# Attention with the keys on the partitions: pairs of key tiles, sums on GpSimd, maxima in a pass of their own

## Chip, cores and metric

One Trainium2 chip, and the kernel runs on 1 of its cores. The metric is the device time of one execution in microseconds (us). Engines: TensorE (PE, its weight loads PEld), VectorE (DVE), ScalarE (ACT), GpSimd (POOL), SyncE (SP, which here only starts DMAs).

## The reference, cut to what matters

The program is one layer of an encoder: a norm and projection, a gated delta rule in chunks for four heads, attention for eight heads, an output projection, a mixture of experts. The change touches the attention alone:

```python
SEQ, Q_BLOCK = 2048, 128
ATT_HEADS, ATT_KV_HEADS, ATT_HEAD_DIM = 8, 2, 64
def one_block(q_blk):                      # 128 queries, all heads
    s = jnp.einsum('bqkgd,bskd->bkgqs', q_blk, k).astype(jnp.float32) * scale
    p = jax.nn.softmax(s, axis=-1).astype(v.dtype)
    return jnp.einsum('bkgqs,bskd->bqkgd', p, v)
```

All is float32 and every query sees all 2048 keys. Four query heads share one head of keys and values; such four are called a group below.

## The kernel before

The stages run one behind the other with a barrier between them: projections, `gated_delta`, `attention`, `mix_out`, routing, experts, `combine`. `attention` (L1216) first loads keys and values, turns the keys so that the 64 channels lie on partitions, and splits each float32 number into a first part (rounded to fp32r) and a rest. `kT` holds first and rest, `v_parts` holds for each key tile the values' first parts in 64 columns and their rests in the other 64.

Then it goes over 16 tiles of 128 queries and, in each, over 8 heads. Per head:

- PE computes the scores with queries on partitions: 4 banks of 512 keys, two matmuls each (`score`, L1372; the 128 rows of `qT_tile` hold a query's first part and its rest, so that both are multiplied at once).
- DVE takes the maximum of each bank (`peak_of`, L1462) and makes `minus_max` (L1467, L1468).
- ACT takes the exponential of each bank with that bias and sums the row in the same instruction (`exp_of`, L1531).
- PE turns the probabilities in 16 pieces of 128x128, so that keys come to the partitions (`turn`, L1386); ACT rounds them out of PSUM (`first_of`, L1539) and DVE makes the rest from PSUM (`rest_of`, L1473). Both write `probs_T`.
- PE multiplies them with `v_parts` for two heads at a time (`weigh`, L1397); ACT copies the result out (`copy_output`, L1548), PE adds the two halves and turns it back (`add_parts`, L1406), and DVE divides by the row's sum (`finish`, L1483 to L1488).

The order is written out by hand, the same pattern for each head: in `tile` of each engine, the scores of the next head stand between the turns and the products of this one. Every engine runs its own list, and they meet at semaphores that count (`Count`). GpSimd only starts one DMA per tile of queries (L1361). Its elementwise work is elsewhere: `gated_delta` gives it six products of 128x512 (L911 to L918) and fourteen of 128x256 (L932) for each chunk, and DVE works beside it there, with `T_f<-T_f,ident_c` (L1023) and `U_f<-ident_c,M_T_f` (L1031) as instructions whose two inputs are both in SBUF.

## Time and profile before

| | |
|---|---|
| time, median of 3 runs | 3559.93 us (3550.91, 3559.93, 3562.29) |
| the profiled execution: its own time, its span | 3554.65 us, 3553.1 us |
| mean granted TensorE clock over the span | 0.945 |
| PE, DVE, ACT, POOL busy over the span | 88%, 69%, 55%, 16% |
| attention, first exponential to last output tile | 1373.31 to 2227.76 us, 854.5 us |

A profile comes from one execution. Times in its rows are microseconds from the span's start unless they are means in ns. In a row of the timeline the first number is the start and the second how long the merged group lasted; two neighbours' starts give the spacing, which is what an engine really spends on an instruction, since successive ones overlap a little. The brackets at the end say how long the engine was idle before it and what released it.

### The profile page before, as it was taken

What the parts mean: (1) busy time and instruction counts of PE and PEld (TensorE: products, weight loads), DVE (VectorE), ACT (ScalarE), POOL (GpSimd) and SP (SyncE); (2) the same over time, 40 slices, a digit from 0 to 9 for tenths busy, and PEclk for the clock granted to TensorE, in tenths of its full rate; (3) what the DMA queues carried; (4) which work ended last, traced back from release to release, by engine and by line L of the source; (5) the groups of instructions that cost most, each with busy time, mean ns of one, the idle gap of its engine ahead of it and who ended that gap; (6) DMA issues with size and microseconds to landing.
All of it is one profiled execution on the core that took longest, in us unless ns stands there. A gap on an engine that the chain in (4) does not pass through costs nothing. (4 is left out here: it accounts for less than half of the span.)

```text
span 3553.1 us, 59184 instructions
## 1 busy us (share of the span) xinstructions
PE 3109.5 (88%) x19008; PEld 2653.0 (75%) x19008; DVE 2463.7 (69%) x3741; ACT 1970.3 (55%) x3444; POOL 558.6 (16%) x597
## 2 busy tenths in 40 slices
PE   7996999499999996999999999799189999999960
PEld 5774877398899895888888888688068888888850
DVE  4555655555555545888888888555379999999956
ACT  4443553244334434777777777222068888888843
POOL 1110000155555530000000000000311111101112
PEclk9998999699999998999999999899599999999985
DMA  4324122311122114000000000544376799968828
GB/s 145 111 90 145 60 72 77 97 60 59 59 68 80 59 39 111 13 15 18 12 15 18 12 9 7 184 177 159 109 274 236 268 360 397 346 239 328 310 105 308
DMA packets 283653, 466.71 MB, mean 131 GB/s; under 512 B 65413, under 2 KB 138117, under 8 KB 282522
## 3 DMA queue, kind: packets, MB, share of 16 engines
q1 hardware_dynamic: 256042, 375.76, 30.9%
q0 software_dynamic: 20736, 65.07, 5.1%
q10 hardware_dynamic: 6768, 24.64, 1.7%
q8 instruction: 44, 0.72, 0.1%
q14 instruction: 63, 0.52, 0.0%
HBM read 358.45 MB, written 107.00 MB: 131 GB/s over the span
## 5 line engine op out<-in xcount | busy, mean ns | idle before, releaser
L1462 DVE TENSOR_REDUCE row_max<-scores 128x1 f32<-128x512 f32 x512 | 350.9, 685 | 54.9 <-PE scores L1372 52.9
L1539 ACT ACTIVATE probs_T<-probs_turned 128x512 fp32r<-128x512 f32 x512 | 295.3, 613 | 163.4 <-PE probs_turned L1386 163.4
L1372 PE MATMUL scores<-kT,qT_tile 128*128 128x512 f32 x1024 | 357.5, 431 | 29.2 <-ACT probs L1531 27.8
L1473 DVE TENSOR_TENSOR probs_T<-probs_turned,probs_T 128x512 fp32r<-128x512 f32 x512 | 341.6, 684 | 35.2 <-ACT probs_T L1539 28.1
L1397 PE MATMUL pv<-probs_T,v_parts 128*128 128x256 f32 x2080 | 352.7, 292 | 0.1
L1531 ACT ACTIVATE probs<-scores,minus_max 128x512 f32<-128x512 f32 x512 | 344.5, 693 | 5.8 <-DVE minus_max L1468 5.8
L1386 PE MATMUL probs_turned<-ident_d,probs 128*128 128x128 f32 x2048 | 316.5, 277 | 7.2 <-DVE probs_T L1473 1.4
L1397 PEld LDWEIGHTS pv<-probs_T,v_parts 128*128 128x128 f32 x2080 | 293.6, 189 | 29.4 <-ACT o_by_channel L1548 10.7
L1386 PEld LDWEIGHTS probs_turned<-ident_d,probs 128*128 128x128 f32 x2048 | 239.1, 140 | 74.4 <-DVE probs_T L1473 39.2
L2240 DVE TENSOR_TENSOR w_piece_rest<-w_up_slots,w_piece_first 128x2048 fp32r<-128x2048 f32 x94 | 215.5, 2292 | 51.7 <-ACT w_piece_first L2161 51.7
L2161 ACT ACTIVATE w_piece_first<-w_gate_slots 128x2048 fp32r x94 | 180.9, 1924 | 123.3 <-issue 71.0
L2240 DVE TENSOR_TENSOR w_piece_rest<-w_down_slots,w_piece_first 128x2048 fp32r<-128x2048 f32 x94 | 215.0, 2288 | 20.6 <-ACT w_piece_first L2161 19.1
L2240 DVE TENSOR_TENSOR w_piece_rest<-w_gate_slots,w_piece_first 128x2048 fp32r<-128x2048 f32 x94 | 215.4, 2292 | 17.1 <-ACT w_piece_first L2161 14.4
L1372 PEld LDWEIGHTS scores<-kT,qT_tile 128*128 128x128 f32 x1024 | 156.6, 191 | 54.3 <-ACT probs L1531 51.7
L2161 ACT ACTIVATE w_piece_first<-w_down_slots 128x2048 fp32r x92 | 176.5, 1921 | 35.6 <-PE up_psum L2303 34.9
L2161 ACT ACTIVATE w_piece_first<-w_up_slots 128x2048 fp32r x94 | 180.1, 1916 | 0.0
L490 PE MATMUL proj_b<-x_first,w_first 128*128 128x512 f32 x384 | 156.8, 408 | 16.4 <-DVE x_rest L615 16.4
L1048 DVE TENSOR_TENSOR T_f<-T_f,bank_fb 128x256 f32<-128x256 f32 x80 | 33.7, 422 | 180.7 <-PE bank_fb L1144 124.9
L2303 PE MATMUL gate_psum<-w_piece_first,rows_T_first 128*128 128x512 f32 x376 | 151.9, 404 | 2.7 <-DVE rows_T_rest L2244 2.7
L2303 PE MATMUL down<-w_piece_first,hidden_T_first 128*128 128x512 f32 x376 | 151.3, 402 | 2.7 <-ACT y_block L2182 2.7
L490 PE MATMUL proj_b<-x_first,w_rest 128*128 128x512 f32 x384 | 152.7, 398 | 0.0
L490 PE MATMUL proj_b<-x_rest,w_first 128*128 128x512 f32 x384 | 152.6, 397 | 0.0
(454 smaller groups left out, 7598.7 us busy)
## 6 DMA issues: line engine op xcount, KB each, us to landing
w_gate_slots<-in_w_gate SPq DMA_DIRECT2D x32, 2048.0 KB, 13.2
w_up_slots<-in_w_up SPq DMA_DIRECT2D x32, 2048.0 KB, 16.0
w_down_slots<-in_w_down SPq DMA_DIRECT2D x32, 2048.0 KB, 9.9
scratch_y<-y_block ACTq DMA_DIRECT2D x47, 512.0 KB, 6.3
scratch_y<-zeros_g SPq DMA_DIRECT2D x17, 512.0 KB, 6.1
x_in<-in_x SPq DMA_DIRECT2D x16, 512.0 KB, 4.0
scratch_xT<-xT_tile POOLq DMA_DIRECT2D x16, 512.0 KB, 4.6
scratch_feat<-features SPq DMA_DIRECT2D x8, 1024.0 KB, 4.1
```

What stands on the lines that cost most here:

```text
L490: ins = pe.matmul(out, w[:, b % 2, k, :], x[:, k, c * 512:(c + 1) * 512], start=k == 0 and x is x_first and w is w_first, stop=k == KD - 1 ...
L1048: dve.tensor_tensor(x, x, change, ALU.subtract).then_inc(t_ready[d].sem, 1)
L1372: ins = pe.matmul(sc[:, c, :], qT[:, j, h, :], kT[:, h // GROUP, part, c * 512:(c + 1) * 512], start=part == 0, stop=part == 1)
L1386: ins = pe.transpose(tr[:, c % TB, q, :], prob[:, h % 2, (4 * c + q) * P:(4 * c + q + 1) * P], ident[:, :])
L1397: ins = pe.matmul(po[:, 0:2 * P], v_parts[:, t, 2 * m // GROUP, :], pT[:, m % 2, part, t, :, :].rearrange("p a b -> p (a b)"), start=t == ...
L1462: own.mark(dve.tensor_reduce(peak[:, h % 2, c:c + 1], sc[:, c, :], AX.X, ALU.max))
L1473: dve.tensor_tensor(part_of(h, 1, c), tr[:, c % TB, :, :], part_of(h, 0, c).bitcast(F32), ALU.subtract).then_inc(parts_ready.sem, 1)
L1531: act.activation(prob[:, h % 2, c * 512:(c + 1) * 512], sc[:, c, :], ACT.Exp, bias=bias[:, h % 2, 1:2], scale=SCALE, accum_out=row_sum[:, ...
L1539: act.activation(part_of(h, 0, c), tr[:, c % TB, :, :], ACT.Copy).then_inc(first_ready.sem, 1)
L2161: act.activation(w_first[:, place(b, j, x), :], src, ACT.Copy).then_inc(w_rounded, 1)
L2240: dve.tensor_tensor(w_rest[:, at_place, :], src, w_first[:, at_place, :].bitcast(F32), ALU.subtract).then_inc(ready.sem, 1)
L2303: ins = pe.matmul(out, x, w[:, at_place, cols:cols + 512], start=start and n == 0, stop=stop and n == 2)
```

## The change

One unit of work is now a tile of 128 queries with one group of four heads; there are 32 units, `Unit.u` from 0 to 31, each in 8 steps `s` of two key tiles (256 keys).

- **Scores with keys on partitions.** `score` multiplies a key tile with the queries of all four heads at once (512 columns): per key tile one matmul with the keys' first parts and one with their rests, whose 65th row of ones adds minus the maximum, held in the 65th row of `q_shift`. The probabilities come out turned, so the 16 turns per head are gone, and so is the second pass over PSUM.
- **Maxima in a pass of their own.** `sweep` computes scores a second time, queries on partitions and first parts of keys only, 1024 keys to a piece, 8 pieces per unit; DVE's `top_of` reduces each. The table in `sweeps` puts them half a unit ahead: steps 0 to 3 do the last four pieces of the next unit, steps 4 to 7 the first four of the one behind it. `turn_shift` and `set_shift` bring the result into `q_shift`, by way of the other group's bank of `pv`.
- **Exponential and first part.** ACT does both in instructions of 128x1024, the first from PSUM to `probs`, the second from `probs` to `probs_first`; DVE subtracts the two, both in SBUF now, into `probs_rest` (`rest_of`). `probs`, `probs_first` and `probs_rest` are rings of 4 steps.
- **Sums on GpSimd.** For each step GpSimd adds the two key tiles of `probs` (`pair`) and adds that to `key_sum` (`total`); `fold` lets PE sum `key_sum` over the partitions and turn the output back. ACT's exponential of step s waits for `pair` and `rest_of` of step s - 4.
- **Loading.** Keys and values come in one DMA each and the keys are doubled by ACT and DVE; the output tiles are stored from SP's queue.

The core of the diff:

```diff
+    S_RING, P_RING = 2, 4
+    LAG = 2
+    PIECES = 2 * GROUP
...
-        pT = sb("probs_T", [P, 2, 2, TILES, 2, P], F32R)
...
+        st = ps("scores_by_key", [P, S_RING, 2, 512])
+        mx = ps("scores_by_query", [P, 2, 512])
+        po = ps("pv", [P, 2, 512])
+        prob = sb("probs", [P, P_RING, 2, 512])
+        p_first, p_rest = sb("probs_first", [P, P_RING, 2, 512], F32R), sb("probs_rest", [P, P_RING, 2, 512], F32R)
+        pair_sum, key_sum = sb("pair_sum", [P, 3, 512]), sb("key_sum", [P, 2, 512])
...
+        def sweeps(un, s):
+            if un.first and s < PAIRS // 2:
+                return [(un.ahead(1), 2 * s), (un.ahead(1), 2 * s + 1)]
+            n, x = (1, s + PIECES // 2) if s < PAIRS // 2 else (2, s - PIECES // 2)
+            return [(un.ahead(n), x)] if un.has(n) else []
...
+                def pair(un, s):
+                    pool.wait_ge(*exped.now(un.u, s + 1))
+                    if s == 0 and un.has(-2):
+                        pool.wait_ge(*folded.now(un.ahead(-2).u))
+                    if s == 1 and un.has(-1):
+                        pool.wait_ge(*summed.last(un.u))
+                    out = pair_sum[:, s % 3, :] if s else key_sum[:, un.g, :]
+                    both = prob[:, s % P_RING, :, :]
+                    pool.tensor_tensor(out, both[:, 0, :], both[:, 1, :], ALU.add).then_inc(added.sem, 1)
+                def total(un, s):
+                    pool.wait_ge(*added.now(un.u, s + 1))
+                    if s > 1:
+                        pool.wait_ge(*summed.now(un.u, s - 1))
+                    acc = key_sum[:, un.g, :]
+                    pool.tensor_tensor(acc, acc, pair_sum[:, s % 3, :], ALU.add).then_inc(summed.sem, 1)
...
+                def tile(i, j):
+                    for un, s in steps(i, j):
+                        pair(un, s)
+                        if s > 1:
+                            total(un, s - 1)
+                        if s == PAIRS - 1:
+                            total(un, s)
...
-                def score(n, h, j, c, free):
-                    if free is not None:
-                        pe.wait_ge(exped.sem, free)
-                    for part in range(2):
-                        ins = pe.matmul(sc[:, c, :], qT[:, j, h, :], kT[:, h // GROUP, part, c * 512:(c + 1) * 512], start=part == 0, stop=part == 1)
+                def score(un, s):
+                    if s >= S_RING or un.has(-1):
+                        pe.wait_ge(*exped.now(un.u, s - S_RING + 1))
+                    for x in range(2):
+                        keys = slice((2 * s + x) * P, (2 * s + x + 1) * P)
+                        pe.matmul(st[:, s % S_RING, x, :], k_first[:, un.g, keys], flat(q_parts[:, un.j, group(un.g), :]), start=True, stop=False)
+                    if s == 0:
+                        pe.wait_ge(*shift_set.now(un.u))
+                    for x in range(2):
+                        keys = slice((2 * s + x) * P, (2 * s + x + 1) * P)
+                        ins = pe.matmul(st[:, s % S_RING, x, :], k_rest[:, un.g, keys], flat(q_shift[:, un.j, group(un.g), :]), start=False, stop=True)
                     ins.then_inc(scored.sem, 1)
...
+                def sweep(un, x):
+                    if x == 0:
+                        pe.wait_ge(*q_ready.now(un.u))
+                    if x or un.has(-1):
+                        pe.wait_ge(*peaked.now(un.u, x))
+                    h, half = un.g * GROUP + x // 2, x % 2
+                    for c in range(2):
+                        ins = pe.matmul(mx[:, c, :], q_parts[:, un.j, h, :], k_first[:, un.g, (2 * half + c) * 512:(2 * half + c + 1) * 512], start=True, stop=True)
+                    ins.then_inc(swept.sem, 1)
...
+                def weigh(un, s):
+                    pe.wait_ge(*rest_ready.now(un.u, s + 1))
+                    if s == 0 and un.has(2):
+                        pe.wait_ge(*q_ready.now(un.ahead(2).u))
+                    for x in range(2):
+                        kt, first, rest = 2 * s + x, p_first[:, s % P_RING, x, :], p_rest[:, s % P_RING, x, :]
+                        both = lambda: pe.matmul(po[:, un.g, :], v_both[:, kt, un.g, :], first, start=kt == 0, stop=kt == TILES - 1)
+                        if kt == 0:
+                            both()
+                        ins = pe.matmul(po[0:ATT_D, un.g, :], v_both[:, kt, un.g, 0:ATT_D], rest, start=False, stop=False)
+                        if kt:
+                            ins = both()
+                    ins.then_inc(weighed.sem, 1)
...
-                    for q in range(4):
-                        ins = pe.transpose(tr[:, c % TB, q, :], prob[:, h % 2, (4 * c + q) * P:(4 * c + q + 1) * P], ident[:, :])
-                    ins.then_inc(turned.sem, 1)
...
+                def fold(un):
+                    pe.wait_ge(*o_copied.now(un.u))
+                    pe.wait_ge(*summed.now(un.u))
+                    for h in range(GROUP):
+                        rows = slice(h * P, (h + 1) * P)
+                        pe.matmul(po[:, un.g, h * ATT_D:(h + 1) * ATT_D], o_turned[:, rows], two_idents[:, :], start=True, stop=True)
+                    for h in range(GROUP):
+                        rows, at_col = slice(h * P, (h + 1) * P), GROUP * ATT_D + h
+                        ins = pe.matmul(po[:, un.g, at_col:at_col + 1], key_sum[:, un.g, rows], ones[:, :], start=True, stop=True)
+                    ins.then_inc(folded.sem, 1)
+                def tile(i, j):
+                    for un, s in steps(i, j):
+                        score(un, s)
+                        todo = sweeps(un, s)
+                        if todo:
+                            sweep(*todo[0])
+                        if s == FOLD and un.has(-1):
+                            fold(un.ahead(-1))
+                        if s == SHIFT_TURN and un.has(1):
+                            if un.has(-1):
+                                pe.wait_ge(*finished.now(un.ahead(-1).u))
+                            turn_shift(un.ahead(1), 1 - un.g)
+                        e = earlier(un, s, LAG)
+                        if e:
+                            weigh(*e)
+                        if s == Q_TURN and un.has(3):
+                            pe.wait_ge(*shift_set.now(un.ahead(1).u))
+                            turn_queries(un.ahead(3), 1 - un.g)
+                        for x in todo[1:]:
+                            sweep(*x)
...
-                def rest_of(n, h, c):
-                    dve.wait_ge(*first_ready.now(n, c + 1))
-                    dve.tensor_tensor(part_of(h, 1, c), tr[:, c % TB, :, :], part_of(h, 0, c).bitcast(F32), ALU.subtract).then_inc(parts_ready.sem, 1)
...
+                def top_of(un, x):
+                    dve.wait_ge(*swept.now(un.u, x + 1))
+                    dve.tensor_reduce(peak[:, un.g, x // 2, x % 2:x % 2 + 1], flat(mx[:, :, :]), AX.X, ALU.max).then_inc(peaked.sem, 1)
+                def minus_max(un):
+                    dve.wait_ge(*peaked.now(un.u))
+                    if un.has(-1):
+                        dve.wait_ge(*shift_turned.last(un.u))
+                    dve.tensor_reduce(shift[:, :, HALF], peak[:, un.g, :, :], AX.X, ALU.max, negate=True).then_inc(shift_ready.sem, 1)
+                def rest_of(un, s):
+                    dve.wait_ge(*first_ready.now(un.u, s + 1))
+                    if s >= P_RING or un.has(-1):
+                        dve.wait_ge(*weighed.now(un.u, s - P_RING + 1))
+                    at_slot = lambda x: x[:, s % P_RING, :, :].rearrange("p a n -> p (a n)")
+                    dve.tensor_tensor(at_slot(p_rest), at_slot(prob), at_slot(p_first).bitcast(F32), ALU.subtract).then_inc(rest_ready.sem, 1)
...
-                def exp_of(n, h, j, c, free=None):
-                    act.wait_ge(*peak_ready.now(n))
-                    if free is not None:
-                        act.wait_ge(turned.sem, free)
-                    act.activation(prob[:, h % 2, c * 512:(c + 1) * 512], sc[:, c, :], ACT.Exp, bias=bias[:, h % 2, 1:2],
-                                   scale=SCALE, accum_out=row_sum[:, j, h, c:c + 1]).then_inc(exped.sem, 1)
...
+                def exp_of(un, s):
+                    act.wait_ge(*scored.now(un.u, s + 1))
+                    if s >= P_RING or un.has(-1):
+                        act.wait_ge(*rest_ready.now(un.u, s - P_RING + 1))
+                        act.wait_ge(*added.now(un.u, s - P_RING + 1))
+                    act.activation(pair_of(prob[:, s % P_RING, :, :]), pair_of(st[:, s % S_RING, :, :]), ACT.Exp, scale=SCALE).then_inc(exped.sem, 1)
+                def first_of(un, s):
+                    act.wait_ge(*exped.now(un.u, s + 1))
+                    if s >= P_RING or un.has(-1):
+                        act.wait_ge(*weighed.now(un.u, s - P_RING + 1))
+                    act.activation(pair_of(p_first[:, s % P_RING, :, :]), pair_of(prob[:, s % P_RING, :, :]), ACT.Copy).then_inc(first_ready.sem, 1)
```

GpSimd's list in the attention's loop. Before, the loop held one DMA start per tile:

```order
L1359 ISA
L1361 ISA
L1361 DMA scratch_o_att<-o_tile 128x512
L1357 REGISTER_ALU
L1357 COMPARE_AND_BRANCH
```

Now, at the end of one unit (step 7) and the start of the next:

```order
L1413 TENSOR_TENSOR pair_sum<-probs 128x512
L1420 TENSOR_TENSOR key_sum<-key_sum,pair_sum 128x512 x2
L1413 TENSOR_TENSOR key_sum<-probs 128x512
L1413 TENSOR_TENSOR pair_sum<-probs 128x512 x2
L1420 TENSOR_TENSOR key_sum<-key_sum,pair_sum 128x512
```

GpSimd gets 15 additions of 128x512 per unit, 8 of L1413 and 7 of L1420, where it had none.

VectorE's list within one head before (`row_max` and `probs_T` of 512 elements, the second reads `probs_turned` in PSUM):

```order
L1462 TENSOR_REDUCE row_max<-scores 128x1
L1473 TENSOR_TENSOR probs_T<-probs_turned,probs_T 128x4x128
L1461 REGISTER_ALU
L1462 TENSOR_REDUCE row_max<-scores 128x1
L115 REGISTER_ALU
L1467 TENSOR_REDUCE minus_max<-row_max 128x1
L115 REGISTER_ALU
L1468 TENSOR_SCALAR minus_max<-minus_max 128x1
L1473 TENSOR_TENSOR probs_T<-probs_turned,probs_T 128x4x128 x2
```

And now, at steps 3 and 4 of a unit:

```order
L1534 TENSOR_REDUCE row_max<-scores_by_query 128x1
L1557 RECIPROCAL over_sum<-pv 128x4
L1562 TENSOR_TENSOR o_tile<-pv,over_sum 128x256
L1548 TENSOR_TENSOR probs_rest<-probs,probs_first 128x1024
L1540 TENSOR_REDUCE minus_max<-row_max 128x4
L1534 TENSOR_REDUCE row_max<-scores_by_query 128x1
```

Each step has one reduction of 1024 elements from PSUM and one subtraction of 1024 with both inputs in SBUF.

TensorE's list for one step now (L1440 and L1445 are `score`, L1456 `sweep`, L1468 and L1465 `weigh` of two steps before):

```order
L1440 MATMUL scores_by_key<-q_parts,k_first 128x512 x2
L1445 MATMUL scores_by_key<-q_shift,k_rest 128x512 x2
L1456 MATMUL scores_by_query<-k_first,q_parts 128x512 x2
L1468 MATMUL pv<-probs_rest,v_both 64x512
L1465 MATMUL pv<-probs_first,v_both 128x512
L1468 MATMUL pv<-probs_rest,v_both 64x512
L1465 MATMUL pv<-probs_first,v_both 128x512
```

Ten matmuls of 512 columns per step, 80 per unit; the turns of L1386 are gone.

## Rows read from the trace of the kernel before

**Rows 1.** Windows, whole attention: us, busy per engine, granted clock, DMA share, GB/s.

```profile
1374.00:2218.00 844.00, 811.79 (x5468) 691.88 (x5468) 736.99 (x1492) 651.35 (x1627) 8.18 (x15) 1.00 0.06 15
```

**Rows 2.** Timeline, DVE, one instruction that comes once per two heads.

```profile
2004.45 0.15 DVE L1483 TENSOR_REDUCE over_sum<-row_sums 128x2 f32<-128x8 f32 x1
...
2017.70 0.15 DVE L1483 TENSOR_REDUCE over_sum<-row_sums 128x2 f32<-128x8 f32 x1
```

**Rows 3.** Groups of the attention: busy us, mean ns; idle before, releaser.

```profile
L1462 DVE TENSOR_REDUCE row_max<-scores 128x1 f32<-128x512 f32 x512 | 350.9, 685 | 54.9 <-PE scores L1372 52.9
L1539 ACT ACTIVATE probs_T<-probs_turned 128x512 fp32r<-128x512 f32 x512 | 295.3, 613 | 163.4 <-PE probs_turned L1386 163.4
L1372 PE MATMUL scores<-kT,qT_tile 128*128 128x512 f32 x1024 | 357.5, 431 | 29.2 <-ACT probs L1531 27.8
L1473 DVE TENSOR_TENSOR probs_T<-probs_turned,probs_T 128x512 fp32r<-128x512 f32 x512 | 341.6, 684 | 35.2 <-ACT probs_T L1539 28.1
...
L1531 ACT ACTIVATE probs<-scores,minus_max 128x512 f32<-128x512 f32 x512 | 344.5, 693 | 5.8 <-DVE minus_max L1468 5.8
L1386 PE MATMUL probs_turned<-ident_d,probs 128*128 128x128 f32 x2048 | 316.5, 277 | 7.2 <-DVE probs_T L1473 1.4
```

**Rows 4.** Timeline, two matmuls of 512 columns in a dense stretch of the projection.

```profile
562.16 0.39 PE L490 MATMUL proj_b<-x_rest,w_first 128*128 128x512 f32 x1
...
562.39 0.39 PE L490 MATMUL proj_b<-x_first,w_rest 128*128 128x512 f32 x1
```

**Rows 5.** Timeline, DVE: two instructions of 512 elements, four of 1024.

```profile
2003.26 1.28 DVE L1473 TENSOR_TENSOR probs_T<-probs_turned,probs_T 128x512 fp32r<-128x512 f32 x2
...
2237.96 4.63 DVE L1723 TENSOR_TENSOR w_out_rest<-w_out_sb,w_out_first 128x1024 fp32r<-128x1024 f32 x4 [4.34 <-DMA gdn_norm_rows<-in_gdn_norm_w]
```

**Rows 6.** Groups behind 1720 us, shapes apart: ACT at 1024 elements.

```profile
L1678 ACT ACTIVATE h_tile<-x_tile 128x1024 f32<-128x1024 f32 x15 | 16.0, 1063 | 9.9 <-DVE x_tile L1735 7.2 <-issue 2.7
```

**Rows 7.** Timeline, POOL in `gated_delta`: 128x512 products.

```profile
695.12 1.03 POOL L911 TENSOR_TENSOR k_tail_f<-k_tokens,scalars 128x512 f32<-128x512 f32 x1 [397.12 <-DVE scalars L994]
...
698.94 1.28 POOL L917 TENSOR_TENSOR k_grown_f<-k_channels,grow_f 128x512 f32<-128x512 f32 x1
700.18 1.27 POOL L918 TENSOR_TENSOR q_grown_f<-q_channels,grow_f 128x512 f32<-128x512 f32 x1
```

**Rows 8.** Timeline, POOL and DVE in `gated_delta`, DVE with two inputs in SBUF.

```profile
702.54 0.69 DVE L1023 TENSOR_TENSOR T_f<-T_f,ident_c 128x512 f32<-128x512 f32 x1
702.64 1.73 POOL L917 TENSOR_TENSOR k_grown_b<-k_channels,grow_b 128x512 f32<-128x512 f32 x1
...
704.31 1.27 POOL L918 TENSOR_TENSOR q_grown_b<-q_channels,grow_b 128x512 f32<-128x512 f32 x1
...
708.41 1.29 POOL L932 TENSOR_TENSOR M_T_b<-L_T_b,level_masks 128x256 f32<-128x256 f32 x1
...
709.66 1.17 POOL L932 TENSOR_TENSOR M_T_f<-L_T_f,level_masks 128x256 f32<-128x256 f32 x1
```

**Rows 9.** The same, in a later chunk.

```profile
744.67 1.30 DVE L1031 TENSOR_TENSOR U_f<-ident_c,M_T_f 128x512 f32<-128x512 f32 x1
744.70 0.72 POOL L932 TENSOR_TENSOR M_T_b<-L_T_b,level_masks 128x256 f32<-128x256 f32 x1
745.38 1.18 POOL L932 TENSOR_TENSOR M_T_f<-L_T_f,level_masks 128x256 f32<-128x256 f32 x1
...
746.52 1.17 POOL L932 TENSOR_TENSOR M_T_b<-L_T_b,level_masks 128x256 f32<-128x256 f32 x1
```

**Rows 10.** Timeline, start and end of the attention.

```profile
1353.11 3.68 PE L1279 MATMUL scores<-ident_d,k_in 128*128 128x128 f32 x16 [19.23 <-DMA v_in<-scratch_v]
...
1368.33 3.78 PE L1372 MATMUL scores<-kT,qT_tile 128*128 128x512 f32 x8 [1.42 <-DVE qT_tile L1478]
1369.58 0.69 DVE L1462 TENSOR_REDUCE row_max<-scores 128x1 f32<-128x512 f32 x1 [1.31 <-PE scores L1372]
...
1373.31 0.69 ACT L1531 ACTIVATE probs<-scores,minus_max 128x512 f32<-128x512 f32 x1 [5.77 <-DVE minus_max L1468]
...
2227.76 0.29 DVE L1488 TENSOR_TENSOR o_tile<-pv_folded,over_sum 128x128 f32<-128x128 f32 x1 [4.45 <-PE pv_folded L1406]
```

More of the change, by code:

```diff
@@ L1328, in attention @@
[L1328 to L1341 removed]
+                    dve.wait_ge(filled, 3)
@@ new lines, in attention, with __init__, ahead, has @@
+        class Unit:
+            def __init__(self, i, j, g):
+                self.i, self.j, self.g = i, j, g
+                self.t = i * 2 + j
+                self.u = self.t * 2 + g
+                self.first = isinstance(i, int) and self.u == 0
+            def ahead(self, n):
+                x = 2 * self.j + self.g + n
+                return Unit(self.i + x // 4, (x % 4) // 2, x % 2)
+            def has(self, n):
+                return not isinstance(self.i, int) or 0 <= self.u + n < UNITS
@@ new lines, in steps, with earlier @@
+        def steps(i, j):
+            for g in range(K):
+                for s in range(PAIRS):
+                    yield Unit(i, j, g), s
+        def earlier(un, s, n):
+            if s >= n:
+                return un, s - n
+            return (un.ahead(-1), s - n + PAIRS) if un.has(-1) else None
+        def sweeps(un, s):
[3 more added lines that the diff above has]
+            return [(un.ahead(n), x)] if un.has(n) else []
@@ L1343, in attention, with over_tiles @@
+        def over_tiles(eng, tile):
+            for j in range(2):
+                tile(0, j)
+            with eng.Fori(1, TILES // 2 - 1) as i:
+                for j in range(2):
+                    tile(i, j)
+            for j in range(2):
+                tile(TILES // 2 - 1, j)
+        START, END = Unit(0, 0, 0), Unit(TILES // 2 - 1, 1, 1)
         with nc.Block() as block:
@@ L1440, in _ @@
-                for b in range(2):
-                    if b:
-                        pe.wait_ge(*q_ready.now(0, b))
-                    turn_queries(0, 0, b)
-                pe.wait_ge(*q_ready.now(0))
-                for c in range(C):
-                    score(0, 0, 0, c, None)
-                pe.wait_ge(blank_set, 1)
-                rounds(pe, None, tile)
-                end = TILES * PAIRS
-                add_parts(end - 2)
-                pe.wait_ge(*parts_ready.last(TILES * H))
@@ L1456, in _ @@
+                turn_queries(START, 0)
+                turn_queries(START.ahead(1), 1)
+                for x in range(PIECES):
+                    sweep(START, x)
+                turn_queries(START.ahead(2), 0)
+                pe.wait_ge(*q_ready.now(1))
+                turn_shift(START, 1)
+                over_tiles(pe, tile)
+                for s in range(PAIRS - LAG, PAIRS):
+                    weigh(END, s)
+                fold(END)
             @block.vector
             def _(dve):
-                own = Chain(dve, own_dve, 2 * (H * (C + 1) + PAIRS * 2))
@@ new lines, in tile @@
+                def tile(i, j):
+                    for un, s in steps(i, j):
+                        e = earlier(un, s, 1)
+                        if e:
+                            rest_of(*e)
+                        if s == MINUS and un.has(1):
+                            minus_max(un.ahead(1))
+                        for x in sweeps(un, s):
+                            top_of(*x)
+                        if s == FINISH and un.has(-1):
+                            finish(un.ahead(-1))
+                        if s == Q_REST and un.has(-1) and un.has(2):
+                            rest_of_queries(un.ahead(2), un.g)
@@ new lines, in set_shift, with copy_output @@
+                def set_shift(un, bank):
+                    act.wait_ge(*shift_turned.now(un.u))
+                    act.activation(flat(q_shift[HALF:HALF + 1, un.j, group(un.g), :]), po[HALF:HALF + 1, bank, :], ACT.Copy).then_inc(shift_set.sem, 1)
+                def copy_output(un):
+                    act.wait_ge(*weighed.now(un.u))
+                    if un.has(-1):
+                        act.wait_ge(*folded.last(un.u))
+                    act.activation(o_turned[:, :], po[:, un.g, :], ACT.Copy).then_inc(o_copied.sem, 1)
@@ new lines, in tile @@
+                def tile(i, j):
+                    for un, s in steps(i, j):
+                        exp_of(un, s)
+                        first_of(un, s)
+                        if s == O_COPY and un.has(-1):
+                            copy_output(un.ahead(-1))
+                        if s == SHIFT_SET and un.has(1):
+                            set_shift(un.ahead(1), 1 - un.g)
+                        if s == Q_FIRST and un.has(3):
+                            first_of_queries(un.ahead(3), 1 - un.g)
```

314 lines of the change are left out of this document (109 added, 205 removed).

## The prediction

> **What bounds the attention now.** I read the windows first: between 1374 and 2218 us all the time is attention, at a granted clock of 1.00, and PE has 811.79 of 844 us busy, DVE 736.99, ACT 651.35, POOL 8.18 [rows 1]. PE's share is inflated, since its records include the pipeline's end, so the windows alone don't name the bound. The timeline gives the period: one instruction that comes once in two heads starts at 2004.45 and again at 2017.70 [rows 2], 13.25 us, so 26.5 us for four heads, which is one unit of the changed kernel. 32 such units are 848 us, against 854.5 us from the first exponential to the last output tile [rows 10]. The groups show no engine that never waits: DVE idles for scores and for ACT, ACT 163.4 us for the turned probabilities, PE for exponentials [rows 3]. It is a ring of handovers with every engine near 80 to 90%, and a rewrite that takes work from all of them can gain.
>
> **The four engines' own work per unit after the change.** *PE:* the dense spacing of a matmul of 512 columns is 0.23 us [rows 4]. 80 of them are 18.2 us; 4 turns of the shift, 4 of queries and 8 small matmuls of `fold` at some 0.12 us add 2.0, in all 20.2 us. *DVE:* two instructions of 512 take 1.28 us, so the spacing is 1.28 - 0.68 = 0.60; four of 1024 take 4.63, so with some 1.22 for one the spacing is 1.14 [rows 5]. 8 reductions and 8 subtractions are 18.2 us; maximum, reciprocal, output tile and the queries' rest add 1.5, in all 19.7 us. *ACT:* 1024 elements take 1.06 us [rows 6]. The copy waits for the exponential of its own step, so the two can't overlap: about 2.1 us a step, 16.8, plus 2.2 for output, queries and shift, 19.0 us. The accumulate reads go. *GpSimd:* 15 additions of 128x512. The nearest rows are its products with two full inputs, which start 1.24 us apart (698.94, 700.18) [rows 7]: 18.6 us. By these four numbers alone the stage would fall from 26.5 to some 21 or 22 us a unit.
>
> **What they cost each other.** The four numbers may not be put side by side, because two of the engines don't run beside one another. `rest_of` used to read one input from PSUM; it now reads two from SBUF. In `gated_delta` the trace has just that beside GpSimd. `U_f`, 128x512 and both inputs in SBUF, lasts 1.30 us where the same shape takes 0.68, and GpSimd's product of 128x256 that began with it ran its normal 0.68 to the next start; the following one then needs 1.14 us to the next start (745.38 to 746.52) instead of 0.68 [rows 9]. They take turns. Beside `T_f`, GpSimd's 128x512 product needs 1.67 us (702.64 to 704.31) instead of 1.24, and at 708.41 a 256-wide one needs 1.25 instead of 0.68 [rows 8, 9]. So one DVE instruction of 512 elements costs GpSimd 0.43, 0.46 or 0.57 us, a mean of 0.49. One of 1024 has the port 1.14 - 0.60 = 0.54 us longer: 1.03 us. Both ends are kept, 0.97 and 1.11.
>
> The changed unit has 8 such subtractions. As long as GpSimd always has a step's probabilities waiting, its own sum is the bound: 15 x 1.24 + 8 x 1.03 + 0.05 for the two dependent totals at step 7 = **26.9 us**, where four heads took 26.5. Does it always have them? The exponential of step s waits for `pair` of step s - 4, so when GpSimd is the slow one three further steps are ready. The longest hole is at step 3, where PE waits in `fold` for the last total, with `weigh` and the scores of step 4 queued behind it, and DVE waits in `finish`. That holds ACT's exponential of step 4 back by some 2 us, while GpSimd has 6 additions, over 7 us, in hand. So the cover holds. DVE's reductions read PSUM and are not charged; DVE's 19.7 us and 8 waits of up to one addition stay within 26.9.
>
> The Trainium skill, SBUF — State Buffer, section Who interferes with whom, says that a DVE instruction with two SBUF inputs and a GpSimd instruction that reads SBUF exclude each other, and that whoever comes first has the shared pair for the whole instruction; a reduction never contends. On who excludes whom the trace agrees (1.30 for 0.68 us). With whole instructions in place of the spacings the sum would be that of the second rival below.
>
> **Moved and removed at no price.** The turns (316.5 us busy, L1386) and ACT's accumulate reads go, but they lay beside other work. The shift's way (maximum, turn, copy into `q_shift`) is done by step 5 for the next unit, 3 steps early; if GpSimd lags, these lag with it. The outputs' DMA moves from POOL's to SP's queue behind the query loads; it is due a tile later.
>
> **Start and end.** Before, PE waits 19.23 us for keys and values, loaded in five DMAs, and turns keys at 1353.11; the first score is at 1368.33 and the first exponential at 1373.31 [rows 10]. Now the keys come first and in longer runs: I take 7 us off, and give 1 back for the added copies. Against that, 8 pieces of maxima must be found before the first exponential, one behind the other since they share a tile: two matmuls (0.23 + 0.4, more at a low clock), a reduction of 1.22 and handovers, about 2.3 us each, 18.4, plus 2.5 for the shift, where 5 us stood. That is 16 more, net +10 us (from +2 to +18). Behind the last exponential GpSimd's last sums, `fold` and `finish` cost 2.2, and 1.1 passes before GpSimd's first addition: 32 x 26.9 + 3.3 = 864.1 against 854.5, +9.7.
>
> **The sum.** 3554.65 + 10 + 9.7 = **3574 us**, made on the profiled execution's own time (span 3553.1 and 1.55 around it), which lies 5.3 us below the median of the three runs. The change is +0.55%. With 0.97 to 1.11 for a subtraction, 1.22 to 1.24 for an addition and the ends of the start, this case spans about 3545 to 3600.
>
> **Rivals.** *(1) They don't exclude each other in this stage*, as if GpSimd could read between DVE's elements. Then PE with 20.2 us is the bound and with waits a unit takes 21.5: 32 x 5.4 = 173 us less, 3401. For it speaks that GpSimd's records are rough; against it all of [rows 8, 9]. Chance 0.14. *(2) The turns are taken by whole instructions.* A 1024-wide subtraction has only short gaps to slip into: 15 x 1.28 + 8 x 1.22 = 29.0 us, 32 x 2.1 = 67 us more, 3641. [rows 9] speaks against it, as 0.46 was charged for an instruction of 0.68. This is also what the skill's rule gives read literally. Chance 0.08. *(3) An addition is cheaper than these products.* `k_tail_f`, with one small input, takes 1.03 us and starts 1.00 apart from its twin [rows 7]. With 1.00: 15.0 + 8.24 + 0.05 = 23.3 us, 115 us less, 3459, so faster than before: GpSimd would have to fetch two full inputs at the price of one. Below 1.20 us per addition the sign turns. Chance 0.06. That leaves 0.72 for the forecast.
>
> **How the numbers follow.** A measurement of this kernel can tell 0.3%, 10.7 us, from no change. Within the forecast's 0.72, a shift of 20 us with ends at -10 and +45 gives 0.52 slower, 0.18 the same, 0.02 faster. Rival 2 adds 0.08 to slower, rivals 1 and 3 add 0.20 to faster: 0.22, 0.18, 0.60. The range runs from rival 3 to rival 2, 3455 to 3642, and leaves rival 1 out; the forecast's own range is 3545 to 3600.
>
> **What would show it.** Right: POOL busy near 100% between the first exponential and the last total, with L1413 and L1420 means well above 1.28 us, `rest_of` (L1548) means above 1.22 (near 1.8, as it waits for an addition), `top_of` at 1.22, and ACT's idle time ended by POOL `pair_sum` or by DVE `probs_rest`. The period from one `over_sum` to the next is 26.9 us. PE's own share falls below 80%. Wrong: POOL idle for more than 10%, or L1548 at 1.22 with L1413 at 1.28 at the same time (rival 1), or a mean of L1413 near 1.0 (rival 3). If ACT or DVE idles on PE instead, the hole at `fold` is deeper than I took it. A granted clock below 1.00, since PE now pauses in every step, would matter only if PE's 20.2 us grew past 26.9.

## The result, and the profile after

After: 3579.15 us, median of 7 runs (3570.34 to 3586.70); before, beside them: 3554.99 us (3550.55 to 3562.29). The ratio is 1.0064, 95% interval 1.0048 to 1.0081: slower by 0.64%, where 0.55% and 3574 us were forecast. It is a small difference, but the interval leaves 1 out. The profiled execution took 3586.70 us, its span 3585.1.

The costliest groups of the page's part 5 (line, engine, op, out<-in | busy us, mean ns | idle before, releaser) and a window within the attention (columns as [rows 1]):

```profile
L1548 DVE TENSOR_TENSOR probs_rest<-probs,probs_first 128x1024 fp32r<-128x1024 f32 x256 | 404.2, 1580 | 29.7 <-ACT probs_first L1603 27.1
L1413 POOL TENSOR_TENSOR pair_sum<-probs 128x512 f32<-128x512 f32 x224 | 409.1, 1832 | 10.1 <-ACT probs L1597 10.1
L1420 POOL TENSOR_TENSOR key_sum<-key_sum,pair_sum 128x512 f32<-128x512 f32 x224 | 402.3, 1796 | 3.0
L1597 ACT ACTIVATE probs<-scores_by_key 128x1024 f32<-128x1024 f32 x256 | 262.3, 1025 | 256.8 <-PE scores_by_key L1445 232.0
L1534 DVE TENSOR_REDUCE row_max<-scores_by_query 128x1 f32<-128x1024 f32 x256 | 311.3, 1216 | 44.1 <-PE scores_by_query L1456 43.2
```

```profile
1400.00:2000.00 600.00, 528.89 (x2320) 394.65 (x2320) 515.10 (x451) 414.79 (x447) 591.21 (x334) 0.93 0.06 15
```

GpSimd, idle before [rows 1], is now busy 98.5% of the time, and its additions last 1.8 us where such an instruction takes 1.28 [rows 7]. The subtraction grew to 1.58; the reduction, on the same engine with its input in PSUM, stays at 1.22. The engine that ACT's idle time is put down to is PE, but PE waits too, so that line alone doesn't name the cause. One row per unit gives the period (duration min/median/max, first and last start):

```profile
L1557 DVE RECIPROCAL over_sum<-pv x32: 182/183/184, 1433.8 to 2261.3; 128x4 f32<-128x4 f32 x32
```

827.5 us over 31 intervals are 26.69 us; [rows 2] gave 26.5 for the same four heads. How it is filled shows in GpSimd's and DVE's rows from the timeline, around a fold:

```profile
1900.29 1.21 DVE L1548 TENSOR_TENSOR probs_rest<-probs,probs_first 128x1024 fp32r<-128x1024 f32 x1
1900.34 2.32 POOL L1413 TENSOR_TENSOR pair_sum<-probs 128x512 f32<-128x512 f32 x1
...
1902.61 1.29 POOL L1420 TENSOR_TENSOR key_sum<-key_sum,pair_sum 128x512 f32<-128x512 f32 x1
...
1906.16 2.28 DVE L1548 TENSOR_TENSOR probs_rest<-probs,probs_first 128x1024 fp32r<-128x1024 f32 x1
...
1909.53 3.64 POOL L1420 TENSOR_TENSOR key_sum<-key_sum,pair_sum 128x512 f32<-128x512 f32 x2
...
1913.13 1.27 POOL L1413 TENSOR_TENSOR key_sum<-probs 128x512 f32<-128x512 f32 x1
1913.22 1.97 PE L1491 MATMUL pv<-two_identities,o_by_channel 128*128 128x64 f32 x8 [2.86 <-POOL key_sum L1420]
1914.36 2.49 POOL L1413 TENSOR_TENSOR pair_sum<-probs 128x512 f32<-128x512 f32 x2
...
1916.80 1.28 POOL L1420 TENSOR_TENSOR key_sum<-key_sum,pair_sum 128x512 f32<-128x512 f32 x1
1916.84 0.18 DVE L1557 RECIPROCAL over_sum<-pv 128x4 f32<-128x4 f32 x1 [5.00 <-PE pv L1494]
...
1920.35 1.02 ACT L1597 ACTIVATE probs<-scores_by_key 128x1024 f32<-128x1024 f32 x1 [8.56 <-PE scores_by_key L1445]
```

An addition that meets a subtraction takes a whole microsecond more (2.32 against 1.29), or the subtraction waits for the addition (2.28 for 1.21). In the hole, from 1913.13 to 1916.80, there is no subtraction, and GpSimd starts its stock of additions 1.22 us apart.

### The profile page after: what moved, and what is told of

The parts are those of the page before. It is cut to its first block and busy times, and to the rows that moved or that the text cites. A ratio compares the mean times of both kernels' runs of the same rounds, so it can differ in the third digit from the quotient of the medians.

```text
span 3585.1 us, 52223 instructions
## 1 busy us (share of the span) xinstructions
PE 3070.6 (86%) x16792; PEld 2535.3 (71%) x16792; DVE 2466.5 (69%) x2871; ACT 1911.7 (53%) x2451; POOL 1377.9 (38%) x1063
## 5 line engine op out<-in xcount | busy, mean ns | idle before, releaser
L1548 DVE TENSOR_TENSOR probs_rest<-probs,probs_first 128x1024 fp32r<-128x1024 f32 x256 | 404.2, 1580 | 29.7 <-ACT probs_first L1603 27.1
L1413 POOL TENSOR_TENSOR pair_sum<-probs 128x512 f32<-128x512 f32 x224 | 409.1, 1832 | 10.1 <-ACT probs L1597 10.1
L1420 POOL TENSOR_TENSOR key_sum<-key_sum,pair_sum 128x512 f32<-128x512 f32 x224 | 402.3, 1796 | 3.0
L1597 ACT ACTIVATE probs<-scores_by_key 128x1024 f32<-128x1024 f32 x256 | 262.3, 1025 | 256.8 <-PE scores_by_key L1445 232.0
L1534 DVE TENSOR_REDUCE row_max<-scores_by_query 128x1 f32<-128x1024 f32 x256 | 311.3, 1216 | 44.1 <-PE scores_by_query L1456 43.2
L1603 ACT ACTIVATE probs_first<-probs 128x1024 fp32r<-128x1024 f32 x256 | 271.5, 1061 | 8.1
L1456 PE MATMUL scores_by_query<-k_first,q_parts 128*128 128x512 f32 x512 | 182.2, 439 | 69.5 <-DVE row_max L1534 68.2
L1468 PE MATMUL pv<-probs_rest,v_both 128*64 128x512 f32 x512 | 210.9, 422 | 3.9 <-DVE probs_rest L1548 3.9
L1465 PE MATMUL pv<-probs_first,v_both 128*128 128x512 f32 x512 | 210.8, 412 | 0.1
L1456 PEld LDWEIGHTS scores_by_query<-k_first,q_parts 128*128 128x128 f32 x512 | 91.6, 201 | 134.1 <-DVE row_max L1534 117.4
L1440 PE MATMUL scores_by_key<-q_parts,k_first 128*128 128x512 f32 x512 | 169.8, 414 | 0.0
L1445 PE MATMUL scores_by_key<-q_shift,k_rest 65*128 65x512 f32 x512 | 167.8, 410 | 0.0
```

The costliest lines, as they stand in the source:

```text
L1413: pool.tensor_tensor(out, both[:, 0, :], both[:, 1, :], ALU.add).then_inc(added.sem, 1)
L1420: pool.tensor_tensor(acc, acc, pair_sum[:, s % 3, :], ALU.add).then_inc(summed.sem, 1)
L1440: pe.matmul(st[:, s % S_RING, x, :], k_first[:, un.g, keys], flat(q_parts[:, un.j, group(un.g), :]), start=True, stop=False)
L1456: ins = pe.matmul(mx[:, c, :], q_parts[:, un.j, h, :], k_first[:, un.g, (2 * half + c) * 512:(2 * half + c + 1) * 512], start=True, stop=True)
L1465: both = lambda: pe.matmul(po[:, un.g, :], v_both[:, kt, un.g, :], first, start=kt == 0, stop=kt == TILES - 1)
L1468: ins = pe.matmul(po[0:ATT_D, un.g, :], v_both[:, kt, un.g, 0:ATT_D], rest, start=False, stop=False)
```

## The experiments

Three explanations are told apart. P: the subtraction and the additions take turns, and their sum fills the unit. R: the additions are slow for a reason of their own. H: the hole at the fold, in which PE waits for the last total, sets the pace. Ratios are to the kernel before on the same chip. Of longer edits only the main lines are shown.

**1. The price by itself.** Between loading and loop four stretches are put in, of twelve GpSimd additions 128x512: alone, then beside twelve DVE instructions of 128x1024 each: a subtraction with two SBUF inputs, one with one input in PSUM, a reduction of PSUM. (The stretches are the edit; the attention is unchanged.)

> Four short stretches are put between the attention's loading and its loop, 12 GpSimd additions of 128x512 in each: alone; beside 12 DVE subtractions of 128x1024 with both inputs in SBUF; beside the same with one input in PSUM; beside 12 reductions of 1024 from PSUM. Theory P (the two take turns on SBUF whenever DVE has two inputs there): additions start 1.24 us apart in stretches 1, 3 and 4, and some 2.3 us apart in stretch 2, where the DVE rows are as far apart too instead of 1.14. Theory R (GpSimd's additions are slow in the attention for a reason of their own, DVE has no part in it): 1.24 in stretch 2 as well. Theory H (the wait at the fold sets the pace) says nothing here.

Timeline of the probe, POOL and then DVE:

```profile
1364.62 14.66 POOL L1391 TENSOR_TENSOR pair_sum<-probs 128x512 f32<-128x512 f32 x12
1379.61 25.46 POOL L1391 TENSOR_TENSOR pair_sum<-probs 128x512 f32<-128x512 f32 x12 [0.33 <-ACTq L1382]
1406.46 14.71 POOL L1391 TENSOR_TENSOR pair_sum<-probs 128x512 f32<-128x512 f32 x12 [1.39 <-SPq L1382]
1421.51 14.66 POOL L1391 TENSOR_TENSOR pair_sum<-probs 128x512 f32<-128x512 f32 x12 [0.33 <-ACTq L1382]
...
1379.63 26.53 DVE L1404 TENSOR_TENSOR probs_rest<-probs 128x1024 fp32r<-128x1024 f32 x12 [17.40 <-PEq L1382]
1406.47 13.67 DVE L1406 TENSOR_TENSOR probs_rest<-scores_by_query,probs 128x1024 fp32r<-128x1024 f32 x12 [0.32 <-PEq L1382]
1421.52 13.67 DVE L1408 TENSOR_REDUCE row_max<-scores_by_query 128x1 f32<-128x1024 f32 x12 [1.38 <-PEq L1382]
```

The subtractions of the second stretch by themselves (duration in ns min/median/max, first and last start):

```profile
L1404 DVE TENSOR_TENSOR probs_rest<-probs x12: 2277/2277/2326, 1379.6 to 1403.9; 128x1024 fp32r<-128x1024 f32 x12
```

Alone, additions start (14.66 - 1.26)/11 = 1.22 us apart, with 1.26 taken off for the last one. Beside the two-input subtraction both engines settle at 2.20 us from start to start: the subtractions at (1403.9 - 1379.6)/11 = 2.21, where one with an input in PSUM starts (13.67 - 1.22)/11 = 1.13 after the one before; the additions at 2.20, ten intervals between 1380.83 and 1402.84, after a first one that took its 1.22. Beside a PSUM input or a reduction neither loses anything. So a subtraction costs GpSimd 0.98 us (predicted 1.03, lower end 0.97), and R falls. The Trainium skill, SBUF — State Buffer, section Who interferes with whom, says that a DVE instruction with at most one SBUF input, outside the modes with two ports, doesn't contend with GpSimd. The third stretch agrees: 14.71 us for the twelve additions, 14.66 alone.

**2. No sums.** The additions, and the waits on them, are left out; `key_sum` is set to 1 once, so the rows aren't divided by their sums.

```diff
-                over_tiles(pool, tile)
+                pool.memset(key_sum[:, :, :], 1.0).then_inc(sums_set, 1)
```

> GpSimd's additions are left out (key_sum is set to 1 once, so the row sums are not computed). P: DVE's rest_of falls from a mean of 1580 ns to 1220, the unit from 26.7 us to the engines' own 20 to 22, 150 to 210 us less than the changed kernel's 3579, so about 3370 to 3430. R gives the same fall of the time, but rest_of keeps 1580 ns. H: the same fall, as nothing is waited for at the fold.

3419.92 us, ratio 0.9611 (0.9596 to 0.9625); period (2095.2 - 1427.1)/31 = 21.55 us; subtraction 1.222. All the rest of the change is worth 3.9%; the sums take it away again. H isn't told apart here, as the wait at the fold went too.

**3. Exponentials stay in PSUM.** The number and size of all instructions stay, but ACT writes the exponential back over its scores, the subtraction and ACT's copy read it there, and GpSimd adds the rounded parts `p_first`, so it now starts behind the copy and not behind the exponential.

```diff
-                        pe.wait_ge(*exped.now(un.u, s - S_RING + 1))
+                        pe.wait_ge(*rest_ready.now(un.u, s - S_RING + 1))
...
-                    dve.tensor_tensor(at_slot(p_rest), at_slot(prob), at_slot(p_first).bitcast(F32), ALU.subtract).then_inc(rest_ready.sem, 1)
+                    dve.tensor_tensor(at_slot(p_rest), st[:, s % S_RING, :, :].rearrange("p a n -> p (a n)"), at_slot(p_first).bitcast(F32), ALU.subtract).then_inc(rest_ready.sem, 1)
...
-                    act.activation(pair_of(prob[:, s % P_RING, :, :]), pair_of(st[:, s % S_RING, :, :]), ACT.Exp, scale=SCALE).then_inc(exped.sem, 1)
+                    act.activation(pair_of(st[:, s % S_RING, :, :]), pair_of(st[:, s % S_RING, :, :]), ACT.Exp, scale=SCALE).then_inc(exped.sem, 1)
...
-                    both = prob[:, s % P_RING, :, :]
+                    both = p_first[:, s % P_RING, :, :].bitcast(F32)
```

> ACT writes the exponentials back to their PSUM bank, rest_of takes its first input from there, and GpSimd adds the rounded first parts (the row sums are those of the rounded parts). The number and size of GpSimd's additions stay at 15 of 128x512, and DVE now has one input in SBUF. P: additions fall to 1.27 us, rest_of to 1.22, a unit takes 21 to 23.5 us (PE and the two-slot ring bind), 100 to 180 us less than 3579: about 3400 to 3480. R: the additions keep 1.8 us and the unit 26.7, 3579. H: at most the share of the hole goes, 3530 or more.

3421.29 us, ratio 0.9611 (0.9598 to 0.9624), and 3419.00 in a second series (0.9609, 0.9589 to 0.9630). Its window, its groups and its period row:

```profile
1400.00:2000.00 600.00, 595.95 (x2855) 457.94 (x2855) 552.00 (x551) 497.93 (x548) 517.52 (x412) 1.00 0.07 17
```

```profile
L1547 DVE TENSOR_TENSOR probs_rest<-scores_by_key,probs_first 128x1024 fp32r<-128x1024 f32 x256 | 312.8, 1222 | 45.6 <-ACT probs_first L1600 43.7
L1412 POOL TENSOR_TENSOR pair_sum<-probs_first 128x512 f32<-128x512 f32 x224 | 288.8, 1289 | 94.4 <-ACT probs_first L1600 92.9
```

```profile
L1556 DVE RECIPROCAL over_sum<-pv x32: 181/182/183, 1426.9 to 2095.5; 128x4 f32<-128x4 f32 x32
```

The period is 21.57 us, PE is busy 99% at a granted clock of 1.00, and 15 additions a unit now cost what none cost in experiment 2. The control that this edit needs, its tighter wait alone with both inputs in SBUF:

> The kernel after the change with one wait made tighter, the same that the version with exponentials in PSUM needs: scores of step s wait for the subtraction of step s-2 and not for its exponential. Both inputs of the subtraction stay in SBUF. Theory P: the turns at the port set the unit, 26.7 us; the tighter wait can only add: 3575 to 3620, so that all of the 158 us between the two versions belongs to the operand's place. Rival T (the tighter wait, which spaces TensorE's scores evenly, is what made the version in PSUM fast): below 3540.

3578.16 us, 1.0064 (1.0041 to 1.0087), as after the change. So the 158 us don't come from the tighter wait. The edit also moves ACT's and GpSimd's operands, and with them the moment at which an addition starts. But in the PSUM version the two still meet, and neither gets longer:

```profile
1902.96 1.28 POOL L1412 TENSOR_TENSOR pair_sum<-probs_first 128x512 f32<-128x512 f32 x1 [1.30 <-ACT probs_first L1600]
1903.00 1.23 DVE L1547 TENSOR_TENSOR probs_rest<-scores_by_key,probs_first 128x1024 fp32r<-128x1024 f32 x1 [0.21 <-ACT probs_first L1600]
```

With the probe's third stretch this leaves the place of the subtraction's input as the cause.

**4. The hole at the fold.** The fold and the finish move from step 3 to step 5, the shift's turn and set from 5 to 6, so that the last total is there earlier than the fold that waits for it.

```diff
-        O_COPY, FOLD, FINISH, MINUS, SHIFT_TURN, SHIFT_SET, Q_TURN, Q_FIRST, Q_REST = 1, 3, 3, 4, 5, 5, 7, 7, 0
+        O_COPY, FOLD, FINISH, MINUS, SHIFT_TURN, SHIFT_SET, Q_TURN, Q_FIRST, Q_REST = 1, 5, 5, 4, 6, 6, 7, 7, 0
```

> The kernel after the change with the fold and the finish at step 5 in place of 3, the shift's turn and set at 6 in place of 5: the last total is then long there when TensorE comes to the fold, and the hole of 8.6 us in ScalarE's row (exponential of step 4) goes. Theory P: GpSimd has additions to do during the hole anyway and stays 98 to 99% busy; the unit stays at 26.7 us, 3570 to 3590. Theory H (the hole sets the pace): up to 6 us less a unit, 3390 to 3500. If the cover was only partly there, between the two: 1 us a unit is 32 us.

3578.63 us, 1.0065 (1.0044 to 1.0086). H falls. PE's wait for the last total shrinks from 46.3 us in all to 11.9, and the granted clock between 1400 and 2000 us rises from 0.93 to 0.98, so PE's clock isn't the bound either. But ACT then waits for GpSimd itself, and the period is (2262.9 - 1441.8)/31 = 26.49 us:

```profile
L1597 ACT ACTIVATE probs<-scores_by_key 128x1024 f32<-128x1024 f32 x256 | 261.6, 1022 | 246.4 <-POOL key_sum L1413 109.8 <-POOL pair_sum L1413 69.1 <-PE scores_by_key L1445 64.9
L1491 PE MATMUL pv<-two_identities,o_by_channel 128*128 128x64 f32 x256 | 33.7, 277 | 11.9 <-POOL key_sum L1420 11.9
```

```profile
L1557 DVE RECIPROCAL over_sum<-pv x32: 164/166/181, 1441.8 to 2262.9; 128x4 f32<-128x4 f32 x32
```

ACT's idle time is nearly the same (246.4, after: 256.8) with other names behind it: whoever ends the idle time needn't be the bound.

**5. More additions.** Four a unit more, on data of their own, after the change and in the version in PSUM.

```diff
+                        if s % 2:
+                            pool.tensor_tensor(spare[:, 2, :], spare[:, 0, :], spare[:, 1, :], ALU.add).then_inc(idled.sem, 1)
```

> The kernel after the change with four additions more a unit on GpSimd, 128x512 on data of their own, whose result nobody reads. Theory P (GpSimd's additions and VectorE's subtractions fill the unit): each costs its own 1.24 us of the path: 32 x 4 x 1.24 = 159 us, so 3738, between 3700 and 3780 (more, if VectorE's wait grows with them). Theory H or any other in which GpSimd has slack: less than 3650.

> The same four additions more a unit in the version with exponentials in PSUM. Theory P: GpSimd's row is 19 x 1.24 = 23.6 us a unit there, against TensorE's 21.75 that bound it, and no subtraction takes a turn: the unit goes by GpSimd at 23.6 to 23.9, 1.8 to 2.2 us more: 3421 + 58 to 69 = 3480 to 3490 (range 3450 to 3510); the four cost some 15 us each here and 40 us each beside subtractions that read SBUF.

3738.77 us (1.0514, 1.0486 to 1.0542) and 3486.46 us (0.9797, 0.9771 to 0.9822). Their period rows:

```profile
L1564 DVE RECIPROCAL over_sum<-pv x32: 182/184/185, 1430.9 to 2408.5; 128x4 f32<-128x4 f32 x32
```

```profile
L1563 DVE RECIPROCAL over_sum<-pv x32: 181/183/184, 1424.9 to 2162.1; 128x4 f32<-128x4 f32 x32
```

31.54 and 23.78 us. After the change an addition costs (31.54 - 26.69)/4 = 1.21 us of the unit, all of it: GpSimd has no slack. In PSUM 19 additions are 23.6 us, and only what goes beyond PE's 21.57 is paid.

**6. Fewer additions.** The seven totals are left out, the eight sums of pairs stay.

```diff
-                        if s > 1:
-                            total(un, s - 1)
-                        if s == PAIRS - 1:
-                            total(un, s)
```

> GpSimd makes only the 8 sums of pairs of a unit; the 7 running totals are left out, key_sum stands at 1 and the fold waits for the last pair alone, so the rows aren't divided by their sums. Theory P (turns at the port, 1.24 us an addition and 1.03 us a subtraction): GpSimd's share falls to 8 x 1.24 + 8 x 1.03 = 18.2 us a unit, below TensorE's 20.2, and the unit goes by TensorE and a VectorE that still waits its turn: 21.4 us as without additions, up to 23.5 if each subtraction still waits about 0.3 us in its chain: 3420 to 3490, centre 3445, GpSimd's additions on average between 1.28 and 1.9 us. Theory H (the hole at the fold sets the pace, as the fold waits for the last total): the hole goes with the totals, 3420. Theory R is out after the probe. A time above 3520 would speak against P, since then half the additions cost nearly as much as all.

3416.00 us, 0.9618 (0.9588 to 0.9648), just below the range of P and near H's 3420; `key_sum` is set to 1 here too. It is experiment 4 that rules H out, not this one. The subtraction took 1.276 us on average, so there were hardly any waits: an addition begins when the exponential ends, the subtraction at the earliest one copy (1.06 us) later, when the addition of 1.24 is nearly over. With a GpSimd that keeps up, the short addition and the subtraction mostly miss each other.

**7. Wider additions.** Seven of 128x1024 in place of fifteen of 128x512, `key_sum` with both key tiles side by side, and 16 one-column matmuls in the fold in place of 8, as the trace counts them.

```diff
-                    pool.tensor_tensor(acc, acc, pair_sum[:, s % 3, :], ALU.add).then_inc(summed.sem, 1)
+                    pool.tensor_tensor(flat2(acc), flat2(acc if s > 1 else prob[:, 0, :, :]), flat2(here), ALU.add).then_inc(added.sem, 1)
```

> The sums are added 1024 wide: per unit 7 additions of 128x1024 in place of 15 of 128x512 (fold sums the two halves). P: 7 x (1.24 + 512 x 0.00215 + 0.1 for the wait on its own result) = 17.1 us and 8 x 1.03 us for the turns with DVE are 25.3 us a unit where it is 26.7, 45 us less: about 3534, faster than before too. R: the additions keep their 1.8 us per 512, so at most 7 x 3.6 = 25.2, much the same. H: no change, 3579, since PE's wait at the fold stays.

A clear miss: 3726.45 us, 1.0465 (1.0451 to 1.0479), (2402.1 - 1440.3)/31 = 31.0 us a unit. Groups:

```profile
L1539 DVE TENSOR_TENSOR probs_rest<-probs,probs_first 128x1024 fp32r<-128x1024 f32 x256 | 556.5, 2177 | 12.8 <-ACT probs_first L1594 10.2
L1413 POOL TENSOR_TENSOR key_sum<-key_sum,probs 128x1024 f32<-128x1024 f32 x192 | 537.7, 2801 | 289.3 <-ACT probs L1588 281.6
```

GpSimd idles 289.3 us, so its sum isn't the bound: the premise of the forecast fell. The subtraction now waits for additions of 2.4 us (one that starts at 1929.90, 0.07 us behind an addition, takes 3.40), with the reduction behind it on DVE and PE's next sweep behind that (PE idles 2.83 us for the reduction until 1934.61). The granted clock falls to 0.90 between 1400 and 2000 us, from 0.93; what that adds wasn't separated. The same sums in the PSUM version:

> The version with exponentials in PSUM, and the sums made by 7 additions of 128x1024 a unit in place of 15 of 128x512 (the edit that gave 3726 us where both inputs lay in SBUF). Theory P: no subtraction meets an addition at the port, so an addition takes 2.4 us, seven 17 us a unit, less than TensorE's 20.2, and VectorE never waits for one: 3421 as with narrow additions, 3410 to 3440. Rival W (the wide additions themselves, through the longer hold on the ring's slot or the fold's wait for the last one, made 3726): above 3500.

3482.99 us, 0.9794 (0.9766 to 0.9822), between the two expectations. So 243 us (3726 - 3483) go with the edit that moves the subtraction's operand (its tighter wait was tried alone only with the narrow additions), and 62 us (3483 - 3421) stay without it, with PE busy as before, 8 more one-column matmuls in the fold and a granted clock of 0.95 in place of 1.00. How these 62 divide wasn't tried.

```profile
1400.00:2000.00 600.00, 594.54 (x2809) 460.21 (x2808) 505.22 (x504) 454.56 (x502) 420.75 (x176) 0.95 0.07 17
```

**8. The start.** The PSUM version, in which the first unit's eight maxima alternate between the two buffers of `scores_by_key` (the sweep's target likewise, and from the third piece on it waits for the reduction two pieces back).

```diff
-                    dve.tensor_reduce(peak[:, un.g, x // 2, x % 2:x % 2 + 1], flat(mx[:, :, :]), AX.X, ALU.max).then_inc(peaked.sem, 1)
+                    dve.tensor_reduce(peak[:, un.g, x // 2, x % 2:x % 2 + 1], flat((st[:, x % 2] if un.first else mx)[:, :, :]), AX.X, ALU.max).then_inc(peaked.sem, 1)
```

> The version with exponentials in PSUM, in which the first unit's eight maxima alternate between the two buffers of scores_by_key, which stand empty then, in place of the one pair of banks: TensorE needn't wait for VectorE between two of them, and the step from piece to piece falls from 2.54 us to VectorE's 1.26 (or, at half clock, about 1.3): 7 x 1.26 = 8.8 us less before the first exponential. Theory P with the start's price as the prediction has it: 3421 - 9 = 3412, between 3408 and 3416. If the start is hidden behind something else (TensorE's low clock, the loads), no change: 3421.

> The version with exponentials in PSUM once more, beside the one with the other start on the same chip: 3421, between 3415 and 3427.

3410.49 us (0.9582, 0.9560 to 0.9603) beside 3419.00 on the same chip: 8.5 us less, and the fastest kernel of this study, 4.2% under the kernel before.

## Why the prediction held, and where it didn't

- **Who excludes whom**: right, by experiments 1 and 3. Moving the operand is worth 158 us.
- **The price of a turn**: 1.03 us was taken, 0.98 measured alone; in the kernel (26.69 - 18.65)/8 = 1.005. The unit, 26.69 us, came 0.2 below the forecast's 26.9.
- **The rule of whole instructions** (rival 2, 29.0 us): not at this size. The Trainium skill calls the pair an exclusive lock in that section, and says, of VectorE's modes with two ports, that the first to issue holds it for the whole instruction; the probe's pair takes 2.20 us, against 1.22 + 1.13 = 2.35 one after the other. That is near whole instructions, counted by their spacing and not by their recorded length (1.22 and 1.28), as rival 2 had it.
- **Rival 1**, 21.5 us a unit and 3401 us, is false for this kernel, but names what the rest of the change is worth: 21.55 and 3419.92 without sums.
- **The hole at the fold** was mis-sized. "That holds ACT's exponential of step 4 back by some 2 us": ACT idled 8.56 us before it. PE waited 2.86 for the total, and the granted clock, 1.00 from 1900 to 1911, was 0.50 (1.2 of 2.4 GHz) from 1913.2 to 1921.8. The fold's first eight matmuls took 1.97 us (in experiment 4's kernel 1.00 us, at a granted clock of 1.00), and all 16 took 3.6. The stock of "6 additions, over 7 us" only just covered it: the first addition that needs step 4's exponential starts at 1921.50, and that exponential ended at 1921.37. Experiment 4 shows that the cover held.
- **"ACT's idle time ended by POOL or DVE"**: wrong. It was put down to PE (232.0 of 256.8), as the hole lies between. Only with the fold moved did GpSimd's name come up for most of it, at the same total time. The prediction had named this sign: ACT idling on PE means a deeper hole at the fold than it took.
- **"PE's own share falls below 80%"**: wrong. PE was busy 528.89 of 600 us, 88%, at a granted clock of 0.93, so its matmuls took longer than at full clock.
- **DVE's subtraction** took 1.58 us, not "near 1.8": more of the waiting fell on GpSimd.
- **The start**: +10 was forecast. The first exponential came at 1394.33, 50.58 us after `gated_delta`'s last `state_b` (1343.75); before, 39.4 (1373.31 - 1333.91). That is +11.2. The pieces came 2.54 us apart, where 2.3 was taken:

```profile
1371.97 1.22 DVE L1534 TENSOR_REDUCE row_max<-scores_by_query 128x1 f32<-128x1024 f32 x1 [0.35 <-PE scores_by_query L1456]
1373.25 1.22 PE L1456 MATMUL scores_by_query<-k_first,q_parts 128*128 128x512 f32 x2 [1.32 <-DVE row_max L1534]
1374.51 1.23 DVE L1534 TENSOR_REDUCE row_max<-scores_by_query 128x1 f32<-128x1024 f32 x1 [1.31 <-PE scores_by_query L1456]
```

  Two matmuls took 1.22 us there, about twice the 0.62 of a fast stretch: PE waited 1.3 us for each reduction, and the granted clock was 0.50 from 1369 to 1391.
- **What the sum had nowhere**: in the profiled execution `gated_delta`, untouched, ended 9.8 us later than before, so its 3586.70 us, the highest of the seven, overstate the change; the median doesn't. And in the first unit GpSimd still waits for exponentials (10.1 us in all), so full turns begin late.
- **Luck in the sum**: from the first exponential (1394.33) to the last output tile (2261.55) were 867.2 us, where 864.1 was forecast. The shorter unit saves some 6.5 us (31 x 0.21), GpSimd's waits in the first unit cost 10.1 (fewer turns there give some of it back), and fold and finish behind the last total took 3.9, at a granted clock of 0.50, where 2.2 was taken. So the forecast's 3574 lies so near 3579 in part because errors of both signs met. (864.1 less 854.5 is 9.6, not 9.7; the sum stays 3574.)

## What to carry over

Before giving work to an idle GpSimd, look where DVE's operands lie: add to GpSimd's row, for each DVE instruction with two SBUF inputs, nearly its start-to-start spacing (here 0.98 us for 1.13). If that sum is the bound, leave one operand in PSUM; here that cost nothing and was worth 4.4%. To name a bound, add a little work to the engine (experiment 5): an idle time's releaser can change while the idle time stays.

## What was not expected of the hardware

- GpSimd and DVE lose alike: the addition goes from 1.22 to 2.20 us, the subtraction from 1.13 to 2.20, in strict turns over twelve pairs, and the pair takes 0.15 us less than both one after the other.
- When GpSimd keeps up with short additions, the same two instructions in the same kernel hardly meet (1.276 us a subtraction, experiment 6). Keeping up isn't enough with long ones: in experiment 7 GpSimd idles, and the subtraction still takes 2.18 us on average. So the price depends on whether the two meet, and not on shares of busy time.
- Longer additions were worse for DVE in this kernel: at 128x1024 a subtraction took 2.18 us on average, at 128x512 1.58, though seven long additions are 16.8 us of GpSimd's work a unit and fifteen short ones 18.6.
